# Two weight panels multiplied in turns at the head of a decoder-layer kernel, with the norm row moved into the third panel

## The chip, the cores and the metric

The kernel runs on one core of one Trainium2 chip. The metric is the device time of one execution in microseconds (us). Before the change it is 1922.96 us, the median of three runs from 1921.97 to 1924.96.

## What is computed

One decoder layer on 512 tokens of width 2048, in float32. Only the first lines matter for this change:

```python
h = rms_norm(x, g_mix_pre[layer])
proj = h @ w_in[layer]
c_q, c_kv, k_r, sq, sk, sv = jnp.split(proj, split_idx, axis=-1)
c_q = rms_norm(c_q, g_cq[layer])
c_kv = rms_norm(c_kv, g_ckv[layer])
...
k_rope = rope(k_r[:, :, None, :], positions)
out_a = mla_attention(q, k_a, v_a)
out_b = swa_attention(sq, sk, sv, sinks[layer], rel_bias)
mix = jnp.concatenate([out_a, out_b], axis=-1) @ w_o[layer]
x = x + rms_norm(mix, g_mix_post[layer])
h = rms_norm(x, g_ffn_pre[layer])
ff = (jax.nn.silu(h @ w_gate[layer]) * (h @ w_up[layer])) @ w_down[layer]
x = x + rms_norm(ff, g_ffn_post[layer])
```

`rope` rotates by angles made from `positions`; `swa_attention` adds a bias looked up in the table `rel_bias`.

## The kernel before, in words

Every engine has an instruction list of its own, written out by hand in its final order (SP for loads, GpSimd or POOL, ScalarE or ACT, VectorE or DVE, TensorE or PE). Semaphores alone tie them together; there is no planner. A wait holds up everything behind it on its engine.

**Three products for one.** Every float32 operand of a large product is split into a high part (`hi`, a rounded copy, made by ScalarE) and the rest (`lo`, made by VectorE as operand minus `hi`). A product is then a *triple* of matmuls, hi·hi + hi·lo + lo·hi, in `three` (lines 708 to 712).

**Input projection.** `w_in` is cut into 19 panels of 128 columns (`IN_PANELS`, lines 63 to 66); panels 0 to 3 give the kv latent, 4 to 7 the q latent. A panel is 2048 x 128, 1 MiB, held as 16 blocks of 128 x 128. It is loaded into `raw[q % 2]`, split into `whi[q % 2]` (`split_hi`, line 443) and `wlo[q % 2]` (`split_lo`, line 455), and multiplied with the activations, block by block: 16 triples, k = 0 to 15, into one PSUM bank. Semaphores: `raw_in` for the load, `hi_ready`, `lo_ready` for the splits, `used` for the last triple. SP fetches panel q when `lo_ready` says that the panel two before has been split (line 722).

**The head.** The activations are x, transposed. x comes in four groups of 512 columns (`xin`, 1 MiB each, semaphores `x_in`), each group being four chunks of 128 columns. For each chunk TensorE makes four 128 x 128 transposes into one of six PSUM banks (`chunk_bank`), ScalarE copies it times the norm gain to `act_hi0` (`copy_hi`), and VectorE makes `act_lo0` (`scaled_lo`, which raises `act_l`). The norm's factor per token is not applied here but later, when a product leaves PSUM. Panel 0's triple k needs chunk k only, so `transposed_and_multiplied` mixes the transposes of later chunks into panel 0's triples; how many chunks lie ahead of triple k stands in `AHEAD_OF` (line 77). Panel 0 is loaded and split in two halves, blocks 0 to 7 and 8 to 15 (`first_in`, `first_hi`, `first_lo`; SP lines 725 to 734, ScalarE 1006 to 1011, VectorE 1553 to 1558). Panel 1 is loaded whole, split at chunk 12, and multiplied after panel 0 is through and after two small operations, the transpose of the other gains (`gain_rows`, line 2286) and the bias table's product (line 2289).

**The norm row.** After the 16 chunk copies ScalarE squares and sums x by token (`token_squares`, four activations of 128 x 2048 with `accum_out`). VectorE makes `mean`, ScalarE its root, VectorE the inverse root and four columns `rcol` (`norm_column`, line 1537). TensorE transposes these into a row (`norm_row`, line 2273, after panel 1), VectorE copies it to `rrow` (`take_norm_row`), and from then on `take` multiplies each finished panel by it (line 1667).

**Behind the row on each engine.** ScalarE, after `mean`: the root, the split of panel 2, then three DMAs on its own queue: `bias_row` (24 KB to DRAM, waited for), `bias_all` (3072 KB, the row broadcast to 128 rows in DRAM) and `pos_i` (256 KB, the positions); then the loop over panels (line 1078): for panel q the split of panel q + 2, then, after `take`, the square of latent block q for the latent's norm (lines 1086 to 1096). For q = 0 no panel is split. VectorE's loop (line 1658): `take` of panel q, `split_lo` of q + 2; at q = 1 `turns` (angles from `pos_i`, which it waits for), at q = 2 `angles` (eight steps), whose result ScalarE needs at q = 2 for its two sines, ahead of the split of panel 5. GpSimd adds the squares (line 944) into `sq_sum`; after panel 4 TensorE sums it over partitions (`latent_sum`, line 2293), waiting for three additions.

Of the kernel before, what the change touches and what calls it, by code (L numbers as in the profile page):

```python
# [35 lines left out]
P = 128  # L36
# [3 lines left out]
TB = S // P  # L40
KD = D // P
# [24 lines left out]
N_IN = len(IN_PANELS)  # L66
# [10 lines left out]
AHEAD_OF = (4, 5, 6, 7, 8, 8, 8, 10, 12, 12, 12, 14, 16, 16, 16, 16)  # L77
# [40 lines left out]
def build(nc, x, positions, g_mix_pre, w_in, g_cq, g_ckv, w_uq, w_ukv, sinks, rel_bias, w_o,  # L118
          g_mix_post, g_ffn_pre, w_gate, w_up, w_down, g_ffn_post, buckets, inv_freq, out):
    ctx = ExitStack()  # L120
    with ctx:
# [6 lines left out]
        def sem(name):  # L128
            return ctx.enter_context(nc.semaphore(name))
# [142 lines left out]
        first_in = [sem(f"first_in{i}") for i in range(2)]  # L272
        first_hi = sem("first_hi")
# [127 lines left out]
        def k16(t):  # L401
            return t[:, :].rearrange("p (k n) -> p k n", k=KD)
# [19 lines left out]
        def f(ap):  # L422

            return ap.bitcast(F32)
# [15 lines left out]
        UNITS = 16  # L440

# [49 lines left out]
        def in_bank(q):  # L491

            return bank[(0, 1, 5)[q % 3] if q < N_IN - 1 else 4]
# [224 lines left out]
        def _(sp_):  # L718
            def fetch(q, src, view):

                if q >= 2:
                    sp_.wait_ge(lo_ready, q - 1)
                sp_.dma_start(view, src).then_inc(raw_in[q % 2], 16)

            for n in range(4):
                cols_n = slice(512 * n, 512 * n + 512)
                sp_.dma_start(xin[:, :, cols_n], x_cols[:, :, cols_n]).then_inc(x_in[n], 16)
                if n < 2:
                    ks = slice(8 * n, 8 * n + 8)
                    c = IN_PANELS[0][2]  # L730
                    sp_.dma_start(k16(raw[0])[:, ks, :], win_v[:, ks, c:c + P]).then_inc(first_in[n], 16)
                if n == 2:
                    c = IN_PANELS[1][2]
                    fetch(1, win_v[:, :, c:c + P], k16(raw[1]))
# [232 lines left out]
        def _(act):  # L967
# [7 lines left out]
            def token_squares(src, junk):  # L975

                for t in range(TB):
# [27 lines left out]
            for c in range(KD):  # L1005
                if c in (2, 6):
                    half = c // 4
                    ks = slice(1024 * half, 1024 * half + 1024)
                    act.wait_ge(first_in[half], 16)
                    nc.scalar.activation(whi[0][:, ks], raw[0][:, ks],  # L1010
                                         ACT.Copy).then_inc((first_hi, hi_ready)[half], 1)
                if c == 12:
                    split_hi(1, 1)
                act.wait_ge(tr, c + 1)
                copy_hi(act_hi0[:, c, :], chunk_bank(c), gpre[:, c:c + 1])
            for n in range(4):
                act.wait_ge(x_in[n], 16)
            token_squares(xin, junk0)
            act.wait_ge(mean_done, 1)
            nc.scalar.activation(root[:, :], mean[:, :], ACT.Sqrt).then_inc(root_done, 1)  # L1020
            split_hi(2, 0)
# [480 lines left out]
        def _(dve):  # L1502
# [44 lines left out]
            def take_norm_row(row, count):  # L1547
                dve.wait_ge(rrow_mm, count)
                nc.vector.tensor_copy(row[:, :], bank[7]).then_inc(rrow_ready, 1)
                dve.wait_ge(rrow_ready, count)  # L1550

            for c in range(KD):
                if c in (2, 6):
                    half = c // 4
                    ks = slice(1024 * half, 1024 * half + 1024)
                    dve.wait_ge((first_hi, hi_ready)[half], 1)
                    nc.vector.tensor_tensor(wlo[0][:, ks], raw[0][:, ks], f(whi[0][:, ks]),  # L1557
                                            ALU.subtract).then_inc((first_lo, lo_ready)[half], 1)
                if c == 12:
                    split_lo(1, 1)  # L1560
                scaled_lo(act_lo0[:, c, :], chunk_bank(c), gpre[:, c:c + 1], act_hi0[:, c, :])
# [4 lines left out]
            nc.vector.tensor_copy(gains[:, KD:], bank[7][:, KD:N_GAIN]).then_inc(gain_cols, 1)  # L1566
# [4 lines left out]

            norm_column(rcol0, 1)
            split_lo(2, 0)
# [666 lines left out]
        def _(pe):  # L2240
# [5 lines left out]
            def transposed_and_multiplied(src, before, wait_src, w_panel, operand):  # L2246

                hi, lo = k16(whi[w_panel % 2]), k16(wlo[w_panel % 2])

                def transpose_chunk(c):  # L2250
                    wait_src(c)
                    if c >= CHUNK_BANKS:
                        pe.wait_ge(act_l, before + c - CHUNK_BANKS + 1)
                    for t in range(TB):
                        last = nc.tensor.transpose(chunk_bank(c)[:, P * t:P * t + P],
                                                   src[:, t, P * c:P * c + P], ident[:, :])
                    last.then_inc(tr, 1)

                transposed = 0
                for k in range(KD):  # L2260
                    while transposed < AHEAD_OF[k]:
                        transpose_chunk(transposed)
                        transposed += 1
                    if k == 0:
                        pe.wait_ge(first_lo, 1)
                    if k == 8:
                        pe.wait_ge(lo_ready, w_panel + 1)
                    pe.wait_ge(act_l, before + k + 1)
                    last = three(bank[0], (hi[:, k, :], lo[:, k, :]), (operand[0][:, k, :], operand[1][:, k, :]),
                                 k == 0, k == KD - 1)  # L2270
                last.then_inc(used, 1)

            def norm_row(col, count):

                pe.wait_ge(rcol_ready, count)
                for t in range(TB):
                    last = nc.tensor.transpose(bank[7][:, P * t:P * t + P], col[:, t, :], ident[:, :])
                last.then_inc(rrow_mm, 1)

            def x_ready(c):  # L2280
                if c % 4 == 0:
                    pe.wait_ge(x_in[c // 4], 16)
            transposed_and_multiplied(xin, 0, x_ready, 0, (act_hi0, act_lo0))
            pe.wait_ge(gain_cols, 1)
            pe.wait_ge(rows_in, 48)
            nc.tensor.transpose(bank[7][:, KD:N_GAIN], gain_rows[:, :],
# [3 lines left out]
                             stop=True).then_inc(bias_mm, 1)  # L2290

# [54 lines left out]
            for q in range(1, N_IN):  # L2346
# [6 lines left out]
                for k in range(KD):  # L2353
                    last = three(in_bank(q), (hi[:, k, :], lo[:, k, :]), (act_hi0[:, k, :], act_lo0[:, k, :]),
                                 k == 0, k == KD - 1)
                    if q == N_IN - 2 and k == 7:
                        window(1)
                last.then_inc(used, 1)
                if q == 1:
                    pe.wait_ge(gain_cols, 2)  # L2360
                    norm_row(rcol0, 1)
# [330 lines left out]
```

## Time and profile before

| | |
|---|---|
| median of three runs | 1922.96 us |
| the profiled execution | 1920.78 us |
| its span, first to last instruction | 1918.9 us |
| granted TensorE clock, mean | 0.998 |
| TensorE matmuls busy | 1881.9 us, 98% |
| VectorE busy | 1515.7 us, 79% |
| ScalarE busy | 915.4 us, 48% |
| GpSimd busy | 53.4 us, 3% |
| SP's DMA queue (q1), share of 16 engines' span | 46.5% |

The page has a part for each engine's busy time, the span in 40 slices, the DMA queues, the chain that ended last and the costliest groups of instructions. A timeline lists instructions by their start; PE is TensorE's matmuls, DVE VectorE, ACT ScalarE, POOL GpSimd, SPq and ACTq the DMA issues of SP and ScalarE. Matmuls overlap: from start to start a 128 x 512 one takes less than the duration it is listed with. Times in this document are counted from the start of the span unless a median is named.

### The profile page before, as it was taken

How to read it: one execution, taken by the hardware profiler on the slowest of the kernel's cores; microseconds unless marked ns; L12 is line 12 of the kernel's file. 1: busy time of each engine (PE TensorE's matmuls, PEld its weight loads, DVE VectorE, ACT ScalarE, POOL GpSimd, SP SyncE). 2: the span in 40 equal slices, each digit the busy share in tenths (PEclk: the TensorE clock that was granted, in tenths of full speed). 3: DMA queues.
4: the chain of work that ended last, by engine and by line, in shares of the span. 5: the costliest groups of instructions: out<-in, count | busy, mean ns of one | idle time of the engine just before them, and what ended most of it. 6: DMA issues, size and time to landing. Idle time of an engine off the chain costs nothing.

```text
span 1918.9 us, 22133 instructions
## 1 busy us (share of the span) xinstructions
PE 1881.9 (98%) x8730; PEld 1559.5 (81%) x8730; DVE 1515.7 (79%) x1606; ACT 915.4 (48%) x1220; POOL 53.4 (3%) x41
## 2 busy tenths in 40 slices
PE   8999999999999999999999999999999999999998
PEld 6888788888887778888888888888888788888886
DVE  5763496676466988888988888888889888888888
ACT  6331394455464645454554545545455733333332
POOL 1210040000000000000000000000000000000000
PEclk9999999999999999999999999999999999999999
DMA  8434201116675245263462643725436866547563
GB/s 245 115 95 114 87 24 61 61 67 246 237 263 197 80 141 183 92 230 113 140 218 78 209 136 117 248 83 175 163 107 230 307 251 236 205 163 268 212 228 131
DMA packets 205251, 314.28 MB, mean 164 GB/s; under 512 B 7555, under 2 KB 142812, under 8 KB 199260
## 3 DMA queue, kind: packets, MB, share of 16 engines
q1 hardware_dynamic: 202112, 306.21, 46.5%
q10 hardware_dynamic: 3036, 6.66, 1.1%
q8 instruction: 69, 1.13, 0.2%
q14 instruction: 34, 0.28, 0.0%
HBM read 263.01 MB, written 52.98 MB: 165 GB/s over the span
## 4 chain that ended last, share of the span: by engine, by line
PE 61%; DVE 3%; issue 1%; DMA 1%; ACT 0%; DVEq 0%; ACTq 0%
PE pair L2584 13%; PE pair L2586 13%; PE pair L2585 13%; PE pair L2633 6%; PE pair L2635 6%; PE pair L2634 6%; PE pair L2595 1%; PE pair L2654 1%; PE pair L2653 1%; PE pair L2652 1%; DVE unit_lo L1866 1%; DMA w_b<-in_w_down 1%; DVE ring_lo L2111 0%; DVE xf_lo L1860 0%; DVE w2a L1891 0%
## 5 line engine op out<-in xcount | busy, mean ns | idle before, releaser
L2584 PE MATMUL pair<-unit_hi,xf_hi 128*128 128x512 f32 x1224 | 481.7, 394 | 7.9 <-DVE unit_lo L1866 7.9
L2586 PE MATMUL pair<-unit_hi,xf_lo 128*128 128x512 f32 x1224 | 477.0, 390 | 0.0
L2585 PE MATMUL pair<-unit_lo,xf_hi 128*128 128x512 f32 x1224 | 476.4, 389 | 0.0
L2584 PEld LDWEIGHTS pair<-unit_hi,xf_hi 128*128 128x128 f32 x1224 | 229.8, 188 | 58.3 <-issue 7.3
L2586 PEld LDWEIGHTS pair<-unit_hi,xf_lo 128*128 128x128 f32 x1224 | 229.7, 188 | 48.6
L2585 PEld LDWEIGHTS pair<-unit_lo,xf_hi 128*128 128x128 f32 x1224 | 230.0, 188 | 46.3
L459 DVE TENSOR_TENSOR wlo<-raw,whi 128x2048 fp32r<-128x2048 f32 (+2 forms) x62 | 131.0, 2119 | 94.5 <-ACT whi L452 94.4
L2633 PE MATMUL pair<-ring_hi,hfs 128*128 128x512 f32 x480 | 187.4, 390 | 1.4 <-ACT ht L1314 0.8
L452 ACT ACTIVATE whi<-raw 128x2048 fp32r<-128x2048 f32 (+2 forms) x62 | 109.6, 1775 | 163.8 <-PE pair L712 155.9
L2634 PE MATMUL pair<-ring_lo,hfs 128*128 128x512 f32 x480 | 186.8, 389 | 0.0
L2635 PE MATMUL pair<-ring_hi,hfs 128*128 128x512 f32 x480 | 186.8, 389 | 0.0
L1433 ACT ACTIVATE ring_hi<-w_b 128x2048 fp32r<-128x2048 f32 (+1 forms) x55 | 95.9, 1760 | 120.8 <-DVE w_b L2091 53.9
L710 PE MATMUL pair<-act_hi,whi 128*128 128x512 f32 x304 | 120.4, 396 | 2.7 <-DVE wlo L1557 1.5
L2111 DVE TENSOR_TENSOR ring_lo<-w_b,ring_hi 128x2048 fp32r<-128x2048 f32 (+1 forms) x55 | 114.9, 2090 | 4.7 <-ACT ring_hi L1433 4.6
L712 PE MATMUL pair<-act_hi,wlo 128*128 128x512 f32 x304 | 118.4, 390 | 0.0
L711 PE MATMUL pair<-act_lo,whi 128*128 128x512 f32 x304 | 118.4, 389 | 0.0
L2123 DVE TENSOR_TENSOR y<-y,pair 128x1024 f32<-128x1024 f32 x63 | 76.5, 1215 | 44.1 <-PE pair L2635 44.1
L2633 PEld LDWEIGHTS pair<-ring_hi,hfs 128*128 128x128 f32 x480 | 90.1, 188 | 21.5 <-DVE ring_lo L2111 2.0
L2635 PEld LDWEIGHTS pair<-ring_hi,hfs 128*128 128x128 f32 x480 | 90.1, 188 | 18.8
L2634 PEld LDWEIGHTS pair<-ring_lo,hfs 128*128 128x128 f32 x480 | 90.1, 188 | 18.6
L710 PE MATMUL pair<-whi,mixt 128*128 128x512 f32 x256 | 100.1, 391 | 0.9 <-issue 0.9
L711 PE MATMUL pair<-wlo,mixt 128*128 128x512 f32 x256 | 99.6, 389 | 0.0
(377 smaller groups left out, 3407.1 us busy)
## 6 DMA issues: line engine op xcount, KB each, us to landing
w_b<-in_w_down SPq DMA_DIRECT2D x40, 1024.0 KB, 5.1
h_forms<-h_stage SPq DMA_DIRECT2D x71, 512.0 KB, 4.9
raw<-in_w_o SPq DMA_DIRECT2D x32, 1024.0 KB, 5.1
hfs<-h_forms SPq DMA_DIRECT2D x30, 1024.0 KB, 8.3
raw<-in_w_in SPq DMA_DIRECT2D x18, 1024.0 KB, 5.8
w1a<-in_w_gate SPq DMA_DIRECT2D x16, 512.0 KB, 3.6
w1a<-in_w_up SPq DMA_DIRECT2D x16, 512.0 KB, 5.4
w1b<-in_w_gate SPq DMA_DIRECT2D x16, 512.0 KB, 3.7
```

The lines of the kernel that those rows point to most:

```text
L452: last = nc.scalar.activation(dst, src, ACT.Copy)
L459: last = nc.vector.tensor_tensor(dst, src, f(hi), ALU.subtract)
L710: nc.tensor.matmul(out_ap, a[0], b[0], start=first, stop=False)
L711: nc.tensor.matmul(out_ap, a[0], b[1], start=False, stop=False)
L712: return nc.tensor.matmul(out_ap, a[1], b[0], start=False, stop=last)
L2111: nc.vector.tensor_tensor(ring(ring_lo, n), weights_form(f_, np_), f(ring(ring_hi, n)), ALU.subtract).then_inc(d_lo, 1)
L2584: nc.tensor.matmul(dst, a[0], w[0], start=(at, k) == (0, 0), stop=False)
L2585: nc.tensor.matmul(dst, a[0], w[1], start=False, stop=False)
L2586: last = nc.tensor.matmul(dst, a[1], w[0], start=False, stop=(at, k) == (3, 1))
L2633: nc.tensor.matmul(dst, a[0], b[0], start=k == 0, stop=False)
L2634: nc.tensor.matmul(dst, a[0], b[1], start=False, stop=False)
L2635: last = nc.tensor.matmul(dst, a[1], b[0], start=False, stop=k == np_ - 1)
```

## The change

The loads of panels 0 and 1 both go in halves, and both first halves are issued between x groups 0 and 1, both second halves between groups 1 and 2. On ScalarE and VectorE the four half splits come at chunks 2, 4, 8 and 12. On TensorE chunks 0 to 3 are transposed first; then come panel 0's triples 0 to 3, panel 1's 0 to 3 with a chunk's transposes after each, panel 0's 4 to 7, panel 1's 4 to 7 and then panel 0's 8 to 11 in the same way, panel 0's 12 to 15, gain and bias, and panel 1's 8 to 15. Panel 1 gets bank 7, the other gains bank 5 and the norm row bank 4. The norm row's transposes move from behind panel 1 to behind the eighth triple of panel 2. ScalarE splits panel 2 between the second and the third token square, no longer after the root; VectorE splits it before `norm_column`.

```diff
-AHEAD_OF = (4, 5, 6, 7, 8, 8, 8, 10, 12, 12, 12, 14, 16, 16, 16, 16)
...
+        HALF_PANELS = {2: (0, 0), 4: (1, 0), 8: (0, 1), 12: (1, 1)}
...
-            return bank[(0, 1, 5)[q % 3] if q < N_IN - 1 else 4]
+            return bank[7 if q == 1 else (0, 1, 5)[q % 3] if q < N_IN - 1 else 4]
...
                 if n < 2:
                     ks = slice(8 * n, 8 * n + 8)
-                    c = IN_PANELS[0][2]
-                    sp_.dma_start(k16(raw[0])[:, ks, :], win_v[:, ks, c:c + P]).then_inc(first_in[n], 16)
-                if n == 2:
-                    c = IN_PANELS[1][2]
-                    fetch(1, win_v[:, :, c:c + P], k16(raw[1]))
+                    for q in range(2):
+                        c = IN_PANELS[q][2]
+                        sp_.dma_start(k16(raw[q])[:, ks, :], win_v[:, ks, c:c + P]
+                                      ).then_inc(((first_in[0], first_in[1]), (second_in, raw_in[1]))[q][n], 16)
...
             for c in range(KD):
-                if c in (2, 6):
-                    half = c // 4
+                if c in HALF_PANELS:
+                    q, half = HALF_PANELS[c]
...
-                if c == 12:
-                    split_hi(1, 1)
                 act.wait_ge(tr, c + 1)
                 copy_hi(act_hi0[:, c, :], chunk_bank(c), gpre[:, c:c + 1])
             for n in range(4):
                 act.wait_ge(x_in[n], 16)
-            token_squares(xin, junk0)
+            token_squares(xin, junk0, 0, 2)
+            split_hi(2, 0)
+            token_squares(xin, junk0, 2, TB)
             act.wait_ge(mean_done, 1)
             nc.scalar.activation(root[:, :], mean[:, :], ACT.Sqrt).then_inc(root_done, 1)
-            split_hi(2, 0)
             act.wait_ge(brow_ready, 1)
...
+            split_lo(2, 0)
             norm_column(rcol0, 1)
-            split_lo(2, 0)
             take_norm_row(rrow0, 1)
...
-            transposed_and_multiplied(xin, 0, x_ready, 0, (act_hi0, act_lo0))
+            for c in range(4):
+                x_transpose(c)
+            for k in range(4):
+                first_panels(0, k)
+            for k in range(4):
+                first_panels(1, k)
+                x_transpose(4 + k)
+            for k in range(4, 8):
+                first_panels(0, k)
+            for k in range(4, 8):
+                first_panels(1, k)
+                x_transpose(4 + k)
+            for k in range(8, 12):
+                first_panels(0, k)
+                x_transpose(4 + k)
+            for k in range(12, KD):
+                first_panels(0, k)
             pe.wait_ge(gain_cols, 1)
...
+            for k in range(8, KD):
+                first_panels(1, k)
...
-            for q in range(1, N_IN):
+            pe.wait_ge(gain_cols, 2)
+            for q in range(2, N_IN):
...
+                    if q == 2 and k == 7:
+                        norm_row(rcol0, 1)
                 last.then_inc(used, 1)
-                if q == 1:
-                    pe.wait_ge(gain_cols, 2)
-                    norm_row(rcol0, 1)
```

`x_transpose` and `first_panels` are the two halves of the old helper: the first waits for its x group and its free bank and makes a chunk's four transposes, the second waits for its half split and its chunk's `act_l` and makes one triple.

## Rows read from the trace of the kernel before

**Rows 1.** The page's first part: busy us, share of the span, instructions.

```profile
PE 1881.9 (98%) x8730; PEld 1559.5 (81%) x8730; DVE 1515.7 (79%) x1606; ACT 915.4 (48%) x1220; POOL 53.4 (3%) x41
```

**Rows 2.** Timeline, TensorE in the head: start, duration, line, operation, count, idle before.

```profile
11.43 0.50 PE L710 MATMUL pair<-act_hi,whi 128*128 128x512 f32 x1 [1.47 <-DVE wlo L1557]
...
12.23 0.60 PE L2255 MATMUL pair<-ident,xin 128*128 128x128 f32 x4
...
13.36 0.60 PE L2255 MATMUL pair<-ident,xin 128*128 128x128 f32 x4
...
26.71 0.50 PE L710 MATMUL pair<-act_hi,whi 128*128 128x512 f32 x1 [1.19 <-DVE act_lo L1520]
...
30.58 0.50 PE L710 MATMUL pair<-act_hi,whi 128*128 128x512 f32 x1
...
41.62 0.60 PE L2277 MATMUL pair<-ident,rcol 128*128 128x128 f32 x4
```

**Rows 3.** Timeline, TensorE: panel 2's first matmul and the latent sum after panel 4.

```profile
41.97 0.48 PE L710 MATMUL pair<-act_hi,whi 128*128 128x512 f32 x1
...
74.73 1.02 PE L2296 MATMUL pair<-sq_sum,ones 128*128 128x512 f32 x2
```

**Rows 4.** Timeline, ScalarE and its DMA issues, 25 to 37 us.

```profile
25.12 1.26 ACT L973 ACTIVATE act_hi<-pair,small 128x512 fp32r<-128x512 f32 x2 [0.30 <-PE pair L2255]
26.28 1.92 ACT L980 ACTIVATE junk<-xin 128x2048 f32<-128x2048 f32 x1
...
34.72 0.34 ACTq L1023 DMA_DIRECT2D bias_row<-brow  x1
...
35.81 1.90 ACT L452 ACTIVATE whi<-raw 128x2048 fp32r<-128x2048 f32 x1
36.24 0.56 ACTq L1025 DMA_DIRECT2D bias_all<-bias_row  x1
```

**Rows 5.** Timeline, VectorE, 34 to 59 us.

```profile
34.42 0.17 DVE L1540 TENSOR_SCALAR small<-small 128x4 f32<-128x4 f32 x1 [3.19 <-ACT junk L980]
...
36.96 0.87 DVE L1544 TENSOR_SCALAR rcol<-ones,small 128x128 f32<-128x128 f32 x4
...
46.18 2.29 DVE L459 TENSOR_TENSOR wlo<-raw,whi 128x2048 fp32r<-128x2048 f32 x1 [1.91 <-ACT whi L452]
51.27 0.43 DVE L1579 CAST ang<-pos_i 128x512 f32<-128x512 int32 x1 [2.80 <-DMA pos_i<-in_positions]
...
56.30 2.29 DVE L459 TENSOR_TENSOR wlo<-raw,whi 128x2048 fp32r<-128x2048 f32 x1 [0.78 <-ACT whi L452]
```

**Rows 6.** DMA queues, 37 to 46 us: packets, MB, share (q10 ScalarE's, q1 SP's).

```profile
q10 hardware_dynamic: 111, 2.73, 97.4%
q1 hardware_dynamic: 15, 0.01, 0.3%
```

**Rows 7.** Timeline, GpSimd: the third addition.

```profile
69.43 2.88 POOL L944 TENSOR_TENSOR sq_sum<-sq_sum,sqt 128x512 f32<-128x512 f32 x1 [9.68 <-ACT sqt L1095]
```

**Rows 8.** Early DMAs: issues in the timeline; size and us to landing.

```profile
1.23 0.50 SPq L731 DMA_DIRECT2D raw<-in_w_in  x1
1.78 0.58 SPq L727 DMA_DIRECT2D xin<-in_x  x1
...
raw<-in_w_in SPq DMA_DIRECT2D x1, 512.0 KB, 7.0
...
xin<-in_x SPq DMA_DIRECT2D x1, 1024.0 KB, 10.1
...
raw<-in_w_in SPq DMA_DIRECT2D x1, 512.0 KB, 11.1
...
gpre_rows<-in_g_mix_pre ACTq DMA_DIRECT2D x1, 8.0 KB, 3.3
```

**Rows 9.** TensorE after its longest idle time: timeline; busy by engine, clock, DMA.

```profile
238.09 0.41 PE L710 MATMUL pair<-kpad_hi,qs_hi 128*128 128x256 f32 x1 [3.32 <-DVE qs_lo L1614]
...
239.00:240.00 1.00, 1.00 (x6) 1.00 (x6) 0.90 (x8) 0.36 (x1) 0.00 (x0) 0.50 0.00 0
```

More of the change, by code:

```diff
@@ L272, in build @@
         first_in = [sem(f"first_in{i}") for i in range(2)]
+        second_in = sem("second_in")
         first_hi = sem("first_hi")
@@ L973, in copy_hi, with token_squares @@
                     nc.scalar.activation(dst, src, ACT.Copy, scale=scale).then_inc(act_h, 1)
-            def token_squares(src, junk):
-                for t in range(TB):
+            def token_squares(src, junk, t0, t1):
+                for t in range(t0, t1):
                     if sumsqs[0]:
@@ L1005, in _ @@
             for c in range(KD):
-                if c in (2, 6):
-                    half = c // 4
+                if c in HALF_PANELS:
+                    q, half = HALF_PANELS[c]
                     ks = slice(1024 * half, 1024 * half + 1024)
-                    act.wait_ge(first_in[half], 16)
-                    nc.scalar.activation(whi[0][:, ks], raw[0][:, ks],
+                    act.wait_ge(((first_in[0], first_in[1]), (second_in, raw_in[1]))[q][half], 16)
+                    nc.scalar.activation(whi[q][:, ks], raw[q][:, ks],
                                          ACT.Copy).then_inc((first_hi, hi_ready)[half], 1)
-                if c == 12:
-                    split_hi(1, 1)
                 act.wait_ge(tr, c + 1)
@@ L1548, in take_norm_row @@
                 dve.wait_ge(rrow_mm, count)
-                nc.vector.tensor_copy(row[:, :], bank[7]).then_inc(rrow_ready, 1)
+                nc.vector.tensor_copy(row[:, :], bank[4]).then_inc(rrow_ready, 1)
                 dve.wait_ge(rrow_ready, count)
             for c in range(KD):
-                if c in (2, 6):
-                    half = c // 4
+                if c in HALF_PANELS:
+                    q, half = HALF_PANELS[c]
                     ks = slice(1024 * half, 1024 * half + 1024)
-                    dve.wait_ge((first_hi, hi_ready)[half], 1)
-                    nc.vector.tensor_tensor(wlo[0][:, ks], raw[0][:, ks], f(whi[0][:, ks]),
+                    dve.wait_ge((first_hi, hi_ready)[half], q + 1)
+                    nc.vector.tensor_tensor(wlo[q][:, ks], raw[q][:, ks], f(whi[q][:, ks]),
                                             ALU.subtract).then_inc((first_lo, lo_ready)[half], 1)
-                if c == 12:
-                    split_lo(1, 1)
                 scaled_lo(act_lo0[:, c, :], chunk_bank(c), gpre[:, c:c + 1], act_hi0[:, c, :])
@@ L1565, in _ @@
             dve.wait_ge(gains_mm, 2)
-            nc.vector.tensor_copy(gains[:, KD:], bank[7][:, KD:N_GAIN]).then_inc(gain_cols, 1)
+            nc.vector.tensor_copy(gains[:, KD:], bank[5][:, KD:N_GAIN]).then_inc(gain_cols, 1)
             dve.wait_ge(bias_mm, 1)
@@ L2244, in _, with x_transpose, first_panels @@
             nc.tensor.transpose(bank[7][:, 0:KD], gpre_rows[:, :], ident[0:KD, 0:KD]).then_inc(gains_mm, 1)
[L2246 to L2271, printed above, removed]
+            def x_transpose(c):
+                if c % 4 == 0:
+                    pe.wait_ge(x_in[c // 4], 16)
+                if c >= CHUNK_BANKS:
+                    pe.wait_ge(act_l, c - CHUNK_BANKS + 1)
+                for t in range(TB):
+                    last = nc.tensor.transpose(chunk_bank(c)[:, P * t:P * t + P], xin[:, t, P * c:P * c + P],
+                                               ident[:, :])
+                last.then_inc(tr, 1)
+            def first_panels(q, k):
+                hi, lo = k16(whi[q]), k16(wlo[q])
+                if k == 0:
+                    pe.wait_ge(first_lo, q + 1)
+                if k == 8:
+                    pe.wait_ge(lo_ready, q + 1)
+                pe.wait_ge(act_l, k + 1)
+                last = three(in_bank(q), (hi[:, k, :], lo[:, k, :]), (act_hi0[:, k, :], act_lo0[:, k, :]),
+                             k == 0, k == KD - 1)
+                if k == KD - 1:
+                    last.then_inc(used, 1)
             def norm_row(col, count):
@@ L2276, in norm_row @@
                 for t in range(TB):
-                    last = nc.tensor.transpose(bank[7][:, P * t:P * t + P], col[:, t, :], ident[:, :])
+                    last = nc.tensor.transpose(bank[4][:, P * t:P * t + P], col[:, t, :], ident[:, :])
                 last.then_inc(rrow_mm, 1)
-            def x_ready(c):
-                if c % 4 == 0:
-                    pe.wait_ge(x_in[c // 4], 16)
-            transposed_and_multiplied(xin, 0, x_ready, 0, (act_hi0, act_lo0))
+            for c in range(4):
[15 more added lines that the diff above has]
+                first_panels(0, k)
             pe.wait_ge(gain_cols, 1)
             pe.wait_ge(rows_in, 48)
-            nc.tensor.transpose(bank[7][:, KD:N_GAIN], gain_rows[:, :],
+            nc.tensor.transpose(bank[5][:, KD:N_GAIN], gain_rows[:, :],
                                 ident[0:N_GAIN - KD, 0:N_GAIN - KD]).then_inc(gains_mm, 1)
```

## The prediction

> **What bounds the kernel now.** I read the page first. TensorE is busy 98% of the span [rows 1], so an edit at the head is worth what TensorE gains or loses there, provided nothing later takes it back. Next came TensorE's timeline of the head, for the waits that the edit could remove. After the first matmul at 11.43 us the engine shows one long idle time, 1.19 us before 26.71, put down to VectorE's `act_lo` [rows 2]. The reader should see how small the prize is: two panels of sixteen triples each and the transposes fill nearly all of 11.43 to 41.62.
>
> Then I followed what is paced by something other than TensorE after the head, in the timelines of the other engines. There is one such chain. ScalarE's `token_squares` end in `mean` [rows 4, 5]; ScalarE then issues `bias_row`, `bias_all` and `pos_i` one after the other [rows 4]; VectorE sits in `turns` until `pos_i` lands [rows 5]; then come the angles, ScalarE's `whi` of panel 5, the last square, and the last of GpSimd's additions [rows 7], for which the `latent_sum` matmul after panel 4 waits. In before this chain ends at 72.31 (69.43 + 2.88) and TensorE asks for it at 74.73 [rows 3, 7]: 2.4 us of slack. The change moves the two ends against each other.
>
> **The change, part by part.** *TensorE in the head.* Instructions are the same in kind and number: 96 matmuls for the two panels, 64 transposes, gain, bias. What differs is the order. A triple costs (41.62 − 30.58)/16 = 0.69 us, a chunk's four transposes (13.36 − 12.23) − 0.69 = 0.44, gain and bias with their hand-over 1.0 (from 26.71 + 4 × 0.69 + 0.1 to 30.58; a first matmul after an idle time takes 0.1 more) [rows 2]. The start at 11.43 stays: its loads and splits are still first. If nothing waits, the two panels end at 11.43 + 32 × 0.69 + 12 × 0.44 + 1.0 + 0.1 = **39.9**, against 41.62: **−1.7 us**.
>
> Does nothing wait? The new panel-1 half is needed by ScalarE at about 11.2, after it has copied chunk 3. Panel 0's first half landed at 1.23 + 7.0 = 8.23 and x chunk group 1 at 1.78 + 10.1 = 11.88, one MiB later [rows 8]. The new half MiB comes in between, at about 10.05, and pushes group 1 by the same 1.8 to 13.7; it is needed at 15.0. Panel 1's first `wlo` then ends near 13.9 and panel 0's first four triples end at 14.3. I cost these splits at nothing; their cover is panel 0's triples, and a half up to 0.8 us late is hidden by them, and beyond that each us is a us lost. Panels 2 and 3 are now fetched at about 22 and 29, since SP waits for the `wlo` of panels 0 and 1; even at the 11.1 us of the longest load of a panel's half [rows 8] they land before 35 and 47, when ScalarE takes them: nothing.
>
> *ScalarE in the head.* The sixteenth chunk's transposes end at 11.53 + 8 × 0.69 + 12 × 1.13 = 30.61, visible to ScalarE 0.28 later; its copy takes 0.58 (two in the 1.16 from 25.12 to 26.28). The squares therefore begin at 31.5, against 26.28, because the chunks are now spread between two panels' matmuls. Four squares at 2.03 and the `whi` of panel 2 now set between them (1.90) put `mean` at 41.5; in before it started at 34.42 [rows 4, 5]. That is **7.1 us later**. Panel 2's `wlo` ends at 31.5 + 2 × 2.03 + 1.90 + 2.29 = 39.75, just in time for TensorE at 39.9.
>
> *The norm row.* Its transposes move into panel 2, after eight triples: 39.9 + 5.5 = 45.4. Its input comes at 41.5 + 3.4 (34.42 to the last `rcol` at 37.83 [rows 5]) = 44.9, so the new wait is free by 0.5. Behind it, however, stand `rrow`, the first `take`, its square, `whi` and `wlo` of panel 3: in before 41.62 to 46.18 + 2.29 = 48.47, or 6.9 us with the wake-up [rows 2, 5]. Panel 3 can start at 52.3 and TensorE gets there at 39.9 + 16 × 0.69 + 0.44 = 51.4: a **new wait of 0.9**. With nothing else TensorE would reach `latent_sum` at 52.3 + 2 × 10.92 = 74.1, 10.92 being a third of 41.97 to 74.73 [rows 2, 3]. So −0.6 against 74.73 is the most that can be gained.
>
> *The three DMAs behind `mean`.* `bias_row` is issued 0.30 after `mean` starts (34.42, 34.72); `bias_all` follows at 36.24, when `bias_row` has landed, 1.5 later; `pos_i` is queued behind it, and VectorE takes it up at 51.27, 15.0 after `bias_all`'s issue [rows 4, 5]. Now `bias_row` goes out at 41.8, while panel 4's load streams (its fetch, for which SP waits on panel 2's `wlo`, is at 39.8). In before the queues were quiet there. The cost of a 24 KB store beside a 1 MiB load isn't in the trace; the nearest rows are the 1.5 alone and the 3.3 of `gpre_rows` beside the first x load [rows 4, 8]. A gain has no reason. I take 2.0, nearer the quiet end, since the row at 3.3 had a start-up in it too. `bias_all` is then issued at 43.8 (43.3 to 45.1).
>
> For `bias_all` and `pos_i` the same 15.0 is the upper bound: in before panel 4's load was issued into the middle of them, at about 40, and had moved 0.01 MB by 46, while the ScalarE queue moved 2.73 MB in the nine us from 37 [rows 6]. Panel 4 now goes ahead and panel 5's load follows at 52.3, so less stands beside them. The lower bound is those nine us scaled to the two transfers' 3.41 MB (3072 and 256 KB), 11.2, plus 0.8 to start (36.24 to 37) and 0.9 to land, 12.9. I take 14.3, nearer the upper, because the big transfer was hardly slowed in before either. `pos_i` lands at **t = 58.1** (56.2 to 60.1).
>
> *From t to `latent_sum`.* In before 51.24 to 72.31 (0.03 to wake VectorE included), less 0.78 in which VectorE waited for panel 4's `whi`, no longer late [rows 5, 7], plus 0.05 to wake TensorE: `latent_sum` at t + 20.34 = 78.4. On the way panel 4's `wlo` is ready at t + 6.6 = 64.7, and TensorE is there at 63.2: a wait of 1.5, then one of 2.8 at `latent_sum`. Both lie inside the same difference, 78.4 − 74.73 = t − 54.39 = **+3.7 us** (1.8 to 5.7), which is −1.7 + 0.1 + 0.9 + 1.5 + 2.8 up to rounding. Behind it nothing more is late: panel 5's `wlo` ends before panel 5 starts, panel 6's seven us early.
>
> **The sum.** The profiled execution took 1920.78 (span 1918.9 and 1.9 around it); +3.7 makes 1924.5. That execution is 2.2 below the median of the runs, 1922.96; the prediction is made for the median: **1926.7**.
>
> **Rivals.**
> 1. *The gain stays.* `pos_i` lands before 56.2, because nothing rides beside it. For it: the SP queue is empty from 45 to 52. Against: the big transfer ran no faster when alone. At 54.4 the sum is 0, below it −0.6: 1922.4 to 1924.8.
> 2. *Slower through a late `pos_i`.* The same chain with the store `bias_row` held up by panel 4's stream. From t = 58.24 on it is over 0.2%; at the bounds, t = 60.1, it is +5.7: 1926.8 to 1928.7. For it: a small DMA beside a large one took 3.3 us [rows 8]. The Trainium skill's page DMA: Bandwidth & Descriptors (Latency and other measured facts) gives HBM's access latency as 0.2 us on average and 2 us at high load; by that, as an estimate, the store takes up to 1.8 us more and the sum is +5.0; no row of before shows this store under load.
> 3. *Slower through TensorE's clock.* After the 3.32 us of idle time before 238.09 the granted clock is 0.50, the lower level of 1.2 GHz, until about 241.4, where it had been 1.00; 1.6 us are lost [rows 9]. After the 1.47 us at the head it stayed 1.00 and the triples kept their pace [rows 2]. The wait of 2.8 lies between. If it falls: 3.7 + 1.6 = +5.3, 1928.3. The Trainium skill's TensorE: Matmul & The Clock Gate (Part 1) says that an idle engine falls to half its clock and has to be busy to get it back; the trace agrees at 238.09.
> 4. *The change doesn't do what it says.* The half of panel 1 lands like panel 0's second half did, 11.1 after an issue at 1.78, so at 12.9 [rows 8]. Split by 15.3, it makes the first panel-1 triple wait 1.0, and everything behind it, `mean` included, moves by that: +4.7, 1927.7.
>
> **How the numbers follow.** Forecast (t from 56.2 to 58.24, clock kept) 0.47; rival 1 0.14; rival 2 0.20; rival 3 0.14; rival 4 0.05. A measurement of this kernel can tell about 0.2% (3.85 us) from no change. The forecast and rival 1 are within it, 0.61; the others are slower, 0.39. No case gives 3.85 us of gain; I leave 0.02 for what I have missed, out of the first two. The range runs from +0.3 to +6.3, which holds the upper part of rival 1 and most of 2 and 3: 1923.3 to 1929.3. The likeliest case's own range is 1924.8 to 1926.8.
>
> **What would show it.** The page of the changed kernel should show panel 1's end near 39.9 and no idle TensorE between 11.43 and there; `mean` near 41.5; `pos_i` landing near 58; TensorE idle before panel 3 (0.9), panel 4 (1.5) and `latent_sum` (2.8), the last released by GpSimd's `sq_sum`; from there on the timeline of before, shifted. I am wrong if `latent_sum` starts before 75, if TensorE idles at panel 1's first triple, or if the shift at `latent_sum` is not the shift at the end.

## The result, and the profile after

The change makes the kernel slower. Its median is 1930.03 us (eight runs, 1927.33 to 1931.0), against 1923.33 for the kernel before on the same chip: a ratio of 1.0032, with a 95% interval from 1.0023 to 1.0042, or +6.7 us (4.4 to 8.1). The forecast was +3.7 and 1926.7, inside 0.2%; its range ended at 1929.3, and the measured median lies 0.7 above that end.

The profiled execution took 1930.94 us (span 1929.1). The page's first part shows TensorE busy 5 us longer for the same 8730 matmuls, where [rows 1] has 1881.9:

```profile
PE 1887.0 (98%) x8730; PEld 1562.8 (81%) x8730; DVE 1516.1 (79%) x1607; ACT 916.5 (48%) x1221; POOL 53.1 (3%) x41
```

TensorE's timeline has the places that the prediction named (start, duration, line, operation, count, idle time before it). The lines answer [rows 2, 3]:

```profile
11.42 0.79 PE L711 MATMUL pair<-act_hi,whi 128*128 128x512 f32 x1 [1.28 <-DVE wlo L1556]
12.01 0.63 PE L712 MATMUL pair<-act_lo,whi 128*128 128x512 f32 x1
12.43 0.63 PE L713 MATMUL pair<-act_hi,wlo 128*128 128x512 f32 x1
...
15.83 0.39 PE L712 MATMUL pair<-act_lo,whi 128*128 128x512 f32 x1
16.06 0.39 PE L713 MATMUL pair<-act_hi,wlo 128*128 128x512 f32 x1
...
47.32 0.60 PE L2269 MATMUL pair<-ident,rcol 128*128 128x128 f32 x4
...
54.22 0.50 PE L711 MATMUL pair<-act_hi,whi 128*128 128x512 f32 x1 [0.81 <-DVE wlo L460]
...
68.32 0.50 PE L711 MATMUL pair<-act_hi,whi 128*128 128x512 f32 x1 [2.92 <-DVE wlo L460]
...
82.00 1.12 PE L2303 MATMUL pair<-sq_sum,ones 128*128 128x512 f32 x2 [2.48 <-POOL sq_sum L944]
```

The three new waits are there, in the forecast places and with the forecast releasers: 0.81 before panel 3, 2.92 before panel 4, 2.48 at the latent sum. The latent sum starts at 82.00, 7.27 later than in before [rows 3]. At the top of the listing is something that was not forecast. From 12.01 to 12.43 two starts lie 0.42 apart; from 15.83 to 16.06 they lie 0.23 apart. The first ten matmuls go at half the pace.

The chain that releases the three waits, from VectorE's and GpSimd's timelines and ScalarE's DMA issues, which answer [rows 4, 5, 7]:

```profile
43.13 0.17 DVE L1539 TENSOR_SCALAR small<-small 128x4 f32<-128x4 f32 x1 [1.64 <-ACT junk L980]
43.35 0.34 ACTq L1022 DMA_DIRECT2D bias_row<-brow  x1
47.46 0.56 ACTq L1024 DMA_DIRECT2D bias_all<-bias_row  x1
61.83 0.43 DVE L1576 CAST ang<-pos_i 128x512 f32<-128x512 int32 x1 [7.66 <-DMA pos_i<-in_positions]
79.10 2.85 POOL L944 TENSOR_TENSOR sq_sum<-sq_sum,sqt 128x512 f32<-128x512 f32 x1 [9.68 <-ACT sqt L1094]
```

`mean` starts at 43.13, `bias_row` goes out at 43.35, `bias_all` follows only at 47.46, and `pos_i` is taken up 14.37 later. The store `bias_row` takes 4.1 us, against 1.5 in before. What it ran beside is seen in SP's queue (issue, time between the two issues of the group) and in the DMA queues from 44 to 46 us (packets, MB, share of 16 engines):

```profile
41.52 13.04 SPq L724 DMA_DIRECT2D raw<-in_w_in  x2
```

```profile
q1 hardware_dynamic: 1277, 0.65, 116.1%
```

Panel 4's load, issued at 41.52, had the queues to itself in those two microseconds; ScalarE's queue, q10, has no row there at all. Its 0.02 MB show between 46 and 48, when the load runs out. The list of DMAs from 41 to 44 us (KB, us to landing) has both:

```profile
raw<-in_w_in SPq DMA_DIRECT2D x1, 1024.0 KB, 5.8
bias_row<-brow ACTq DMA_DIRECT2D x1, 24.0 KB, 4.1
```

The load lands at 47.3, the store just behind it, at 47.4.

### The profile page after: what moved, and what is told of

It reads as the page before. It is cut to its first block, busy times and chain, and to the rows that moved or that the text cites. A ratio compares the mean times of both kernels' runs of the same rounds, so it can differ in the third digit from the quotient of the medians.

```text
span 1929.1 us, 22138 instructions
## 1 busy us (share of the span) xinstructions
PE 1887.0 (98%) x8730; PEld 1562.8 (81%) x8730; DVE 1516.1 (79%) x1607; ACT 916.5 (48%) x1221; POOL 53.1 (3%) x41
## 3 DMA queue, kind: packets, MB, share of 16 engines
q1 hardware_dynamic: 202128, 306.21, 46.2%
## 4 chain that ended last, share of the span: by engine, by line
PE 60%; DVE 4%; issue 1%; DMA 1%; ACT 0%; DVEq 0%; ACTq 0%
PE pair L2591 13%; PE pair L2593 13%; PE pair L2592 13%; PE pair L2640 6%; PE pair L2642 6%; PE pair L2641 6%; PE pair L2602 1%; DVE unit_lo L1863 1%; PE pair L2661 1%; PE pair L2659 1%; PE pair L2660 1%; DMA w_b<-in_w_down 1%; DVE ring_lo L2108 0%; DVE xf_lo L1857 0%; DMA h_forms<-h_stage 0%
## 5 line engine op out<-in xcount | busy, mean ns | idle before, releaser
L711 PE MATMUL pair<-whi,mixt 128*128 128x512 f32 x256 | 100.1, 391 | 0.9 <-issue 0.9
L713 PE MATMUL pair<-whi,mixt 128*128 128x512 f32 x256 | 99.6, 389 | 0.0
```

Source lines behind the costliest of these rows:

```text
L711: nc.tensor.matmul(out_ap, a[0], b[0], start=first, stop=False)
L713: return nc.tensor.matmul(out_ap, a[1], b[0], start=False, stop=last)
```

## The experiments

The theory after this result: the slowdown is the late chain from `mean` over `bias_row`, `bias_all` and `pos_i` to the latent sum, and the store beside panel 4's load makes it longer than forecast. The rivals: the new order of matmuls (the half pace at the head, or the moved norm row) costs the time by itself; or TensorE's clock falls after the new waits. Each median below is compared with that of the kernel before, run beside it on the same chip.

**The positions issued first.** The change as it is, except that `pos_i` no longer stands behind the store and the broadcast. VectorE now waits for the store (`row_out`) as well as for `pos_i` before it writes `ang`, which lies in the same memory as `brow`, the row that is stored.

```diff
             act.wait_ge(brow_ready, 1)
+            act.dma_start(pos_i[:, :], positions.broadcast_to([P, S])).then_inc(pos_in, 16)
...
-            act.dma_start(pos_i[:, :], positions.broadcast_to([P, S])).then_inc(pos_in, 16)
...
+                dve.wait_ge(row_out, 16)
```

> The changed kernel with one edit: pos_i is issued ahead of bias_row and bias_all instead of behind them. Theory 1 (the loss is the late landing of pos_i, which starts the angle chain that latent_sum waits for): pos_i lands by about 48 us instead of 61.8, TensorE's waits before panel 4 (2.9) and before latent_sum (2.5) vanish, only the 0.8 before panel 3 is left, latent_sum starts at about 76 instead of 82.0, and the median is about 1924.1 us. Rival (the loss lies in the new order of the head and its first ten matmuls at half rate; the waits only take up time that would be lost anyway): the median stays above 1928 us.

Measured: 1923.43, ratio 1.0003 (0.9994 to 1.0012). The whole loss is gone. TensorE's timeline:

```profile
11.46 0.50 PE L711 MATMUL pair<-act_hi,whi 128*128 128x512 f32 x1 [1.28 <-DVE wlo L1556]
...
52.27 0.50 PE L711 MATMUL pair<-act_hi,whi 128*128 128x512 f32 x1 [0.81 <-DVE wlo L460]
...
74.17 1.02 PE L2304 MATMUL pair<-sq_sum,ones 128*128 128x512 f32 x2
```

and its DMAs from 41 to 47 us (KB, us to landing):

```profile
pos_i<-in_positions ACTq DMA_DIRECT2D x1, 256.0 KB, 4.7
bias_row<-brow ACTq DMA_DIRECT2D x1, 24.0 KB, 4.4
```

The waits before panel 4 and at the latent sum are gone, the one before panel 3 stays. The store is as slow as in after, 4.4, and costs nothing: it lands at 46.2, and VectorE, which still waits for it, turns to `pos_i` only at 52.1. In this execution the head runs at full pace, and the latent sum starts at 74.17. The prediction had 74.1 as the most that the new order can give "with nothing else". So in this pair of profiles the order of the matmuls is worth what was forecast, 0.6 us at the latent sum; the medians show no gain. The loss is in the issue order of three DMAs.

**The old head with a late store.** The kernel before, with `bias_row` held until the first panel's `take`.

```diff
             act.wait_ge(brow_ready, 1)
+            act.wait_ge(taken, 1)
```

> The kernel before with one wait more: ScalarE issues bias_row, and with it bias_all and pos_i, only after the first take, 9 us later than now. The head is the old one. Theory 1: pos_i lands at about 62 us (43.7 + 4 for the store beside panel 4's load + 14.4), latent_sum starts at about 82.3 instead of 74.7, the median is about 1930.9 us, the loss of the change without the change. Rival (the head's order is what costs): the median stays at 1923.3 us.

Measured: 1930.2, ratio 1.0036 (1.0023 to 1.0050): after's loss, with the old order of matmuls. TensorE's timeline:

```profile
68.86 0.50 PE L710 MATMUL pair<-act_hi,whi 128*128 128x512 f32 x1 [2.59 <-DVE wlo L459]
...
82.54 1.12 PE L2297 MATMUL pair<-sq_sum,ones 128*128 128x512 f32 x2 [2.50 <-POOL sq_sum L944]
```

The same two waits stand at the same two places. The rival that blames the new order falls. That `pos_i` was taken up where I had put it, at 62.36 for a forecast of about 62, is luck: the head ran at half pace, so that the store went out at 46.00 instead of 43.7, and the store took 2.1 instead of 4. The DMAs from 42 to 47 us:

```profile
raw<-in_w_in SPq DMA_DIRECT2D x1, 1024.0 KB, 5.6
bias_row<-brow ACTq DMA_DIRECT2D x1, 24.0 KB, 2.1
```

Panel 4's load went out at 42.29 and landed at 47.9; the store went out 3.7 later and landed at 48.1. As in after, it lands with the load, and here less of the load was left.

**The old head with a half-late store.** The same, held only until `rcol`.

```diff
             act.wait_ge(brow_ready, 1)
+            act.wait_ge(rcol_ready, 1)
```

> The kernel before with the three DMAs held by 3.2 us instead of 9 (ScalarE issues bias_row only when the rcol columns are there). Theory 1 with 2.4 us of slack before latent_sum: pos_i lands at about 54.4, the chain ends at about 74.8, where TensorE asks for it: no change, at most 0.5 us, median 1923.1 to 1923.6. Rival (a later pos_i costs what it is later): +3.2, 1926.3 us.

Measured: 1926.08, ratio 1.0017 (1.0008 to 1.0026), +3.1 us. I had expected no change, and the median is the rival's. The profile:

```profile
56.74 0.43 DVE L1580 CAST ang<-pos_i 128x512 f32<-128x512 int32 x1 [6.18 <-DMA pos_i<-in_positions]
78.19 1.13 PE L2297 MATMUL pair<-sq_sum,ones 128*128 128x512 f32 x2 [1.18 <-POOL sq_sum L944]
```

`bias_row` goes out at 40.04 and `pos_i` is taken up at 56.74, not at 54.4, because this head ran at half pace too and `mean` starts at 36.54 instead of 34.42. The chain ends 5.8 later than in before (75.28 + 2.86 = 78.14) and TensorE asks 2.3 later; less the slack of 2.4, that leaves the wait of 1.18. It is smaller than the median's loss (1.5 to 5.0 us by its interval); the rest I did not trace. With before and e3 this gives three points, and the loss rises with the one time: `pos_i` taken up at 51.27, 56.74 and 62.36, medians of 0, +3.1 and +7.1. Some 2.1 to 2.3 of each of the two later times is the half pace of the head, which delays TensorE as well.

**The store without the load beside it.** The change, with panel 4's load held until the store has landed.

```diff
+                if q == 4:
+                    sp_.wait_ge(row_out, 16)
```

> The changed kernel with one wait more: SP fetches panel 4 only after bias_row has landed. Theory 1 with the store slowed by panel 4's load: bias_row lands 1.5 to 2 us after its issue instead of 4.1, pos_i 2 to 2.6 us earlier, latent_sum at 79.4 to 80, median 1927.4 to 1928. Panel 4's load is late behind bias_all but is not needed before 63 us. Rival (the store is slow for another reason, or panel 4's late load becomes the new wait): bias_row still takes about 4 us, or TensorE waits longer before panel 4, and the median is 1930 us or more.

Measured: 1930.04, ratio 1.0039 (1.0026 to 1.0051): no gain, though 1927.4 to 1928 was expected. The DMAs from 42 to 58 us:

```profile
bias_all<-bias_row ACTq DMA_DIRECT2D x1, 3072.0 KB, 13.9
raw<-in_w_in SPq DMA_DIRECT2D x2, 1024.0 KB, 14.3
pos_i<-in_positions ACTq DMA_DIRECT2D x1, 256.0 KB, 14.9
bias_row<-brow ACTq DMA_DIRECT2D x1, 24.0 KB, 1.5
```

Alone, the store takes 1.5 again, so the 2.6 us are the load's doing: that step is shown. But the held load now rides beside the broadcast. `pos_i` lands 14.9 after its issue instead of 13.7, is taken up at 60.44 instead of 61.83, and of the 2.6 only 1.4 reach the chain. In this execution those were then lost to the clock, as two views show, TensorE's timeline and the stretch from 82 to 84 us (length, busy time by engine, granted clock, DMA share, GB/s):

```profile
80.64 2.08 PE L2305 MATMUL pair<-sq_sum,ones 128*128 128x512 f32 x2 [2.52 <-POOL sq_sum L946]
```

```profile
82.00:84.00 2.00, 2.00 (x5) 1.22 (x4) 2.00 (x2) 1.18 (x2) 0.00 (x0) 0.54 1.17 324
```

The pair of matmuls took 2.08 instead of 1.12. This is the prediction's third rival, seen here in one execution; in after the clock stayed at 1.00 behind waits of 2.92 and 2.48. Whether the other four runs of e2 lost their gain in the same way, no trace shows.

**The norm row alone.** The kernel before, with only the norm row moved behind the eighth triple of panel 2.

```diff
+                    if q == 2 and k == 7:
+                        pe.wait_ge(gain_cols, 2)
+                        norm_row(rcol0, 1)
...
-                if q == 1:
-                    pe.wait_ge(gain_cols, 2)
-                    norm_row(rcol0, 1)
```

> The kernel before with one part of the change alone: the norm row's transposes behind the eighth triple of panel 2 instead of ahead of panel 2. Theory 1: panel 3 can start 6.9 us after the row, TensorE is there 0.8 to 0.9 earlier and waits; pos_i lands as in before; latent_sum at about 75.6 in a head at full rate; median +0.9, about 1924.0 us. Rival: the move costs nothing (1923.1) or, with the rest of the loss, several us.

Measured: 1925.29, ratio 1.0012 (1.0003 to 1.0021), +2.3 us (0.6 to 4.0). TensorE's timeline has the wait in its forecast size:

```profile
54.20 0.50 PE L710 MATMUL pair<-act_hi,whi 128*128 128x512 f32 x1 [0.84 <-DVE wlo L459]
```

The measured loss is above 0.84, but its interval holds it. The profiled execution, 1922.34, was the fastest of the eleven. In it the latent sum starts at 76.14, 1.4 later than in before; 0.84 of that is the wait and 0.2 a later first matmul (11.63), and 0.4 I did not trace.

**Both waits away.** The change, `pos_i` first, and panel 3 split ahead of the norm row.

```diff
             act.wait_ge(mean_done, 1)
...
+            split_hi(3, 1)
             act.wait_ge(brow_ready, 1)
+            act.dma_start(pos_i[:, :], positions.broadcast_to([P, S])).then_inc(pos_in, 16)
...
+            split_lo(3, 1)
             take_norm_row(rrow0, 1)
...
-                if 0 < q < N_IN - 1:
+                if 1 < q < N_IN - 1:
```

> The changed kernel with pos_i first, and panel 3 split before the norm row is taken (its split needs panel 1's end and its own load, not the row). Theory 1: no TensorE wait is left between 11.4 us and latent_sum, which starts at about 75.3 us with the head at half rate as in the profile (73.3 with a head at full rate); median 1923.3 us, 0.8 below the kernel with pos_i first alone. Rival: removing the second wait changes nothing, because something else is just behind it.

Measured: 1923.31, ratio 1.0000 (0.9991 to 1.0009). TensorE has no wait left between 40 and 80 us, and yet the latent sum starts at 75.11, since this execution's head ran at half pace as after's did. No gain over e1 is shown.

**What the half pace is.** Two kernels with eight constant matmuls ahead of the first transposes, whose results nothing reads: the kernel before (e5), and the last one (e6).

```diff
+            for _ in range(4):
+                nc.tensor.matmul(bank[0][:, 0:P], ident[:, :], ones[:, :], start=True, stop=True)
...
+            for _ in range(4):
+                nc.tensor.matmul(bank[0][:, 0:P], ident[:, :], ones[:, :], start=True, stop=True)
```

> The kernel before with eight small matmuls of constants on TensorE while it waits for x in the first 6 us (they add work and feed nothing). Theory of the head's rate (whether the first triples run at 0.69 or at 1.28 us is drawn in each execution, because TensorE has been idle): with the extra work the sixteen first transposes take about 0.11 us each instead of 0.22 and every execution's first triples run at 0.69; the first triple starts up to 0.7 earlier; the median falls by 0.6 to 2, to about 1921.5 us, and the spread between executions shrinks. Rival (the rate has nothing to do with what TensorE did before): transposes and triples as in before, median 1923.1 us.

> The changed kernel with pos_i first, panel 3 split early, and the same eight matmuls in the first 6 us. If the head's rate and the two removed waits are all there is: latent_sum at about 72.5 to 73.3 us, median 1920.5 to 1921.5 us, faster than both kernels. Rival (something else stands just behind): not below the kernel before with the eight matmuls.

Measured: 1924.55, ratio 1.0006 (0.9997 to 1.0015), and 1923.93, ratio 1.0003 (0.9994 to 1.0011). Neither gained, though a gain was expected of both. TensorE's timeline of e5, and its stretch from 12 to 14 us:

```profile
6.63 2.68 PE L2259 MATMUL pair<-ident,xin 128*128 128x128 f32 x16
11.42 0.66 PE L710 MATMUL pair<-act_hi,whi 128*128 128x512 f32 x1 [2.11 <-DVE wlo L1557]
11.88 0.63 PE L711 MATMUL pair<-act_lo,whi 128*128 128x512 f32 x1
12.30 0.63 PE L712 MATMUL pair<-act_hi,wlo 128*128 128x512 f32 x1
```

```profile
12.00:14.00 2.00, 2.00 (x8) 1.62 (x7) 0.69 (x2) 0.18 (x1) 0.00 (x0) 0.50 1.08 373
```

The sixteen transposes took 2.68 instead of before's 3.48, but the first triple still waits for VectorE's `wlo`, now 2.11, and behind that idle time the granted clock is 0.50, the level of 1.2 GHz, at a pace of 0.42 to 0.43 from start to start. In after the same pace stands at the same place, and yet the view prints 1.00 for 12 to 14 us. The trace's list of granted clocks explains it: its first entry begins at 15.79 us in after, and at 9.62 in before; ahead of its first entry the view prints 1.00. So a pace at the head is to be read from starts. By it, the head runs full from the first triple in before, e1 and e8, and at half pace for some four microseconds in after, e2, e3, e4 and e7 (and for some 3.5 in e5 and e6). Old and new heads are in both lists.

**The idle time filled too.** Seven more such matmuls just ahead of the first triple: with both waits away (e9), in the kernel before (e10), in the change as it is (e11).

```diff
+            for _ in range(7):
+                nc.tensor.matmul(bank[0][:, 0:P], ident[:, :], ones[:, :], start=True, stop=True)
```

> The changed kernel with pos_i first and panel 3 split early, and with constant matmuls both while TensorE waits for x (as in the run with eight of them) and in its 2 us of idle time before the first triple; they feed nothing. Theory (the head's first triples run at half rate because TensorE stood idle just before): no triple of the head takes longer than 0.7, latent_sum starts at 72.8 to 73.5 us, median 1920.8 to 1921.5, faster than both kernels by about 0.1%. Rival (half rate is not tied to the idle time): ten matmuls at 0.43 us as before, median 1923 to 1924.

> The kernel before with the same constant matmuls in both idle times of the head. Theory: no triple at half rate, latent_sum at 74.7 in this profile too, where most profiles so far had it at 76.4 to 78; median about 1921.5, 1.5 below the kernel before, with a smaller spread. Rival: median 1923, half-rate triples as before.

> The changed kernel with the same constant matmuls and nothing else. Theory: the head at full rate puts mean at 41.5 as I had reckoned it, the whole chain behind it 1.7 to 2.0 us earlier, pos_i at about 60, latent_sum at about 80.2 with its waits; median about 1928.2. So of the loss only that part was the head's rate, the rest is the chain. Rival (the late chain is itself only a result of the slow head): median near 1923.

All three profiles now have full pace from the first triple, as the theory said. Measured: e9 1920.5, ratio 0.9991 (0.9982 to 1.0000); e10 1923.34, ratio 1.0003 (0.9994 to 1.0011); e11 1929.74, ratio 1.0036 (1.0023 to 1.0049). TensorE's timelines, first e10, then e11:

```profile
74.86 1.02 PE L2302 MATMUL pair<-sq_sum,ones 128*128 128x512 f32 x2
```

```profile
10.75 0.50 PE L711 MATMUL pair<-act_hi,whi 128*128 128x512 f32 x1 [0.78 <-DVE wlo L1556]
...
51.78 0.50 PE L711 MATMUL pair<-act_hi,whi 128*128 128x512 f32 x1 [1.04 <-DVE wlo L460]
...
66.76 0.50 PE L711 MATMUL pair<-act_hi,whi 128*128 128x512 f32 x1 [3.77 <-DVE wlo L460]
...
67.79 0.62 PE L712 MATMUL pair<-act_lo,whi 128*128 128x512 f32 x1
68.21 0.63 PE L713 MATMUL pair<-act_hi,wlo 128*128 128x512 f32 x1
...
80.45 1.12 PE L2309 MATMUL pair<-sq_sum,ones 128*128 128x512 f32 x2 [0.90 <-POOL sq_sum L944]
```

With full pace in both heads, the change still costs 6.4 us by the medians and 5.6 at the latent sum (e11's first triple even starts 0.8 before e10's). e11 is the sharpest case: its head is done 2.7 us earlier than after's (the norm row is at 44.65 instead of 47.32), but the store takes 5.0 there and `pos_i` is taken up only 1.6 earlier, at 60.26, so that the wait before panel 4 grows to 3.77. Behind that wait the clock fell: eight starts lie some 0.43 apart. The 1.6 us that this cost came out of the wait at the latent sum, which is 0.90 instead of 2.48. In the kernel before the filling is worth nothing that could be measured, though I had expected a gain. e9 is the fastest of all, 2.0 us under before, with the end of its interval at no difference; its latent sum starts at 73.57.

## Why the prediction came out wrong

**What was right.** The chain was named, each wait stood where it was forecast, and most terms hold: 0.81 before panel 3 (forecast 0.9), 14.37 from `bias_all`'s issue to `pos_i` (14.3), 20.17 from there to the latent sum (20.34), and −0.6 as the most that the new order gives (e1's profile, where the norm row at 45.37 and the latent sum at 74.17 are within 0.1 of the forecast). Panel 1's first triple does not wait, so the fourth rival falls. The second rival, a `pos_i` made late by a slow store, is what happened; it had a chance of 0.20, and the median lies beyond its upper end of 1928.7. The third, the fall of the clock behind a new wait, was seen in two executions (e2 behind 2.52, e11 behind 3.77) and not in after's.

**The step that failed: the store.** I took 2.0 for `bias_row` beside panel 4's load, between 1.5 and 3.3. It measured 4.1 in after, 4.4 in e1, 4.5 in e4, 4.4 in e6, 5.2 in e9 and 5.0 in e11, outside both bounds; alone, in e2, 1.5. I had set the 3.3 of [rows 8] as the upper end, and had then leaned away from it because a start-up was in it. A small DMA beside one large load is a poor bound for another such pair: nothing in that row said how much of the load stood ahead of it. That amount is what counts here. In these six profiles and in e3 the load of panel 4 takes 5.6 to 6.7 us, and the store lands 0.1 to 0.9 us after the load has landed, whether it was issued 1.8 us behind it (after, 4.1 us) or 3.7 (e3, 2.1 us). The 0.1 to 0.2 are those of after, e3 and e11; in e1, e4, e6 and e9, where `pos_i` goes out just ahead of the store on its queue, it is 0.7 to 0.9. With the prediction's own times, a load at 39.8 and a store at 41.8, and the 5.8 us that the load took in after, the store would have been put at about 3.9, an estimate. The Trainium skill's DMA: Bandwidth & Descriptors (Latency and other measured facts), by whose 2 us at high load the prediction estimated a sum of +5.0, was nearer than my choice; the store's 2.6 us on top of 1.5 is more than that page gives too.

In the profiled pair the latent sum is 7.27 late, and the terms give it: the forecast 3.7, plus 2.0 for the store (`mean` to `bias_all`'s issue is 4.33, not 2.3), plus 1.6 for a `mean` at 43.13 instead of 41.5, less 0.1 on the way from `pos_i`.

**The term that was missing: the head's pace.** Those 1.6 come from the half pace. I priced all 32 triples at the 0.69 of [rows 2], from an execution whose head ran full. That read one execution as the kernel. The Trainium skill's TensorE: Matmul & The Clock Gate (Part 1) says that one kernel shows different counts of slow matmuls at its start from run to run; the traces agree, with none in before and e8 and six in e3 and e7, whose heads are the same instructions (and ten in after, none in e1), and I gave it no price. It explains little or nothing of the ratio, however. In e3 and e7 the old head loses as much to it (the norm row is at 43.86 and 43.72 instead of 41.62), and with full pace in e10 and e11 the difference stays. So for the medians the sum is 3.7 + 2.0 = 5.7, inside the measured 4.4 to 8.1. e11's 5.6 at the latent sum is close to it, in part by luck: its `mean` starts at 40.46, 1.0 ahead of the forecast, and its store takes 0.9 more than after's.

**"The shift at the latent sum is the shift at the end."** In the profiled pair it is not: 7.27 becomes 10.2. Most of the difference is the clock again, at two waits that both kernels have. The first is the 3.32 us of [rows 9]; the second is one of 2.33, which TensorE's timeline of before has as

```profile
683.25 0.50 PE L2584 MATMUL pair<-unit_hi,xf_hi 128*128 128x512 f32 x1 [2.33 <-DVE unit_lo L1866]
683.58 0.39 PE L2585 MATMUL pair<-unit_lo,xf_hi 128*128 128x512 f32 x1
683.81 0.39 PE L2586 MATMUL pair<-unit_hi,xf_lo 128*128 128x512 f32 x1
```

and after as

```profile
691.79 0.79 PE L2591 MATMUL pair<-unit_hi,xf_hi 128*128 128x512 f32 x1 [2.33 <-DVE unit_lo L1863]
692.38 0.63 PE L2592 MATMUL pair<-unit_lo,xf_hi 128*128 128x512 f32 x1
692.80 0.63 PE L2593 MATMUL pair<-unit_hi,xf_lo 128*128 128x512 f32 x1
```

with these two stretches of after:

```profile
246.00:250.00 4.00, 4.00 (x21) 4.00 (x20) 3.79 (x24) 3.00 (x11) 1.90 (x1) 0.50 0.40 112
692.00:694.00 2.00, 2.00 (x5) 1.60 (x6) 2.00 (x2) 1.99 (x4) 0.00 (x0) 0.50 0.50 145
```

After the same wait, the one execution keeps 0.23 from start to start and the other falls to 0.43. At the first wait the clock stays low until 241.7 in before and until 251.3 in after, which makes up 1.1 of the 2.9 us; at the second, eight matmuls take 3.43 instead of 1.95, or 1.5 more, of which 0.5 is made up at a later wait of 0.41 that only before has. The remaining 0.8 comes in small steps that I did not trace. The fall at the second wait is in 7 of the 13 profiles, with old and new heads among them (e3 and e7 have it, e11 does not), so I count it as a draw of the execution and not as the change's work. Two profiles are too few to compare to better than some 3 us of 1920.

**What stays open.** The medians differ by 6.7, and the terms give 5.7; the interval covers the difference, and no run here resolves it. Of the 3.3 us from the forecast median to the measured one, the store is 2.0, the median of the kernel before, 1923.33 instead of 1922.96, is 0.4, and the rest is that open difference. What decides, in one execution, the pace of the head and the clock's fall at the two waits isn't shown. That the store lands when the load beside it has landed is seen in seven profiles; why its queue moves next to nothing until the load is nearly through isn't shown.

## What to carry to other kernels

When an edit moves a step later, follow every DMA that the step issues and ask two things: who waits for the last of them in its queue, and what large load it will meet at its new time. A transfer that needs nothing of a chain (here the positions) does not belong behind it on one queue: issuing it first took back the whole loss. Price a small store that is issued behind a load by what is left of that load at its issue, or by a measurement of the pair, and otherwise leave its upper bound wide.

## What the runs showed of the hardware

- A 24 KB store to DRAM landed in 1.5 us alone. Issued 1.8 to 2.3 us behind a 1 MiB load it took 4.1 to 5.2 us, issued 3.7 us behind it 2.1 (e3); in these seven profiles it landed 0.1 to 0.9 us after the load. Holding the load back (e2) kept the store at 1.5 but put the load beside a 3 MiB copy inside DRAM and the 256 KB queued behind that: the copy took 13.9 us instead of after's 12.0, and the 256 KB landed after 14.9 instead of 13.7. Copies with a load issued 6 us or more behind them took 12.0 to 13.1 (after, e3, e11), so not all of the 1.9 need be the load's doing.
- At the head the trace's clock view prints 1.00 until its first entry (9.62 us in before, 15.79 in after), while the pace there can be half; starts of equal matmuls tell.
- Idle times of 2.3 to 2.9 us were followed by the lower clock in some executions (2.52 in e2, 2.33 in after) and not in others (2.92 and 2.48 in after, 2.33 in before). The wait of 3.32 that every profile has was followed by it in 12 of the 13, not in e3. The Trainium skill's TensorE: Matmul & The Clock Gate (Part 1) has an idle engine fall to half its clock; here that held for only some of the idle times of one length.
